# Feed-forward passes split 896/384 and 640/384 tokens, gate casts moved to ScalarE, rotary tables loaded behind the first weights

## What was changed

Four things: the split of tokens over the feed-forward passes, with tiles mapped to the part that holds their last column; rotary tables issued after the first two weight tiles, and GpSimd no longer waiting for them; gate weights issued from ScalarE's queue; the cast of the gates' high part on ScalarE, with the low part shared by GpSimd and VectorE.

```diff
 # input_projection, sync
-            sp.dma_start(cos[:, :, :], ...).then_inc(rope_in, 16)
-            sp.dma_start(sin[:, :, :], ...).then_inc(rope_in, 16)
...
-            each_tile(sp, body)
+            each_tile(sp, body, 0, 1, False)
+            sp.dma_start(cos[:, :, :], ...).then_inc(rope_in, 16)
+            sp.dma_start(sin[:, :, :], ...).then_inc(rope_in, 16)
+            each_tile(sp, body, 1)
 # input_projection, gpsimd
-            pool.wait_ge(rope_in, 32)
 # gated_linear_attention: the eight loads of wg go from sync to scalar, behind wg_zero
+            act.wait_ge(wg_zero, 1)
+            for base in (0, 64):
+                for d in range(2):
+                    act.dma_start(wg[...], t["w_gate"]...).then_inc(load["w"], 16)
+                    act.dma_start(wg[...], t["b_gate"]...).then_inc(load["w"], 16)
 # gated_linear_attention, gpsimd: pairs 0, 2, 4 only
-            for j in range(PAIRS):
+            for j in range(0, PAIRS, 2):
 # scalar, between the logarithms
+            def high_part(j):
+                act.wait_ge(g_done, j + 1)
+                act.copy(ghi[:, 2 * j:2 * j + 2, :], gate[:, j, :]...).then_inc(ghi_done, 1)
 # vector, pairs 1 and 3
-                dve.wait_ge(g_done, j + 1)
-                dve.tensor_copy(ghi[:, 2 * j:2 * j + 2, :], ...).then_inc(ghi_done, 1)
+                if j >= 2 and j % 2 == 0:
+                    dve.wait_ge(ghi_done, j)
+                    dve.tensor_tensor(glo[:, 2 * j - 2:2 * j, :], gate[:, j - 1, :]..., ghi[...], ALU.subtract).then_inc(glo_dve, 1)
 # swiglu
-        passes = [alone(CHUNKS[0]) if last else [[CHUNKS[0], CHUNKS[2]]] * 2, alone(CHUNKS[1])]
+        first_token = N_CTX if last else 0
+        left = T - 3 * P
+        wide = 384 if last else 512
+        passes = [[[(first_token, wide), (first_token + wide, left - first_token - wide)]] * 2, alone((left, 3 * P))]
...
-        group_of = [1 + 3 * k // 2 for k in range(NT)]
+        group_of = [1 + 4 * k // 3 for k in range(NT)]
...
         def tiles_of(p):
-            return [(c, t0 // P + a, columns(p, 1, c).start + a * P) for c, (t0, tn) in enumerate(passes[p][1]) for a in range(tn // P)]
+            parts = passes[p][1]
+            count = sum(tn for _, tn in parts) // P
+            part_of = [next(c for c in range(len(parts)) if columns(p, 1, c).stop >= (a + 1) * P) for a in range(count)]
+            return [(part_of[a], parts[0][0] // P + a, a * P) for a in range(count)]
```

More of the change, by code:

```diff
@@ L637, in _ @@
         def _(sp):
-            sp.dma_start(cos[:, :, :], t["rope_cos"].rearrange("a p n -> p a n")).then_inc(rope_in, 16)
-            sp.dma_start(sin[:, :, :], t["rope_sin"].rearrange("a p n -> p a n")).then_inc(rope_in, 16)
             def body(n, i, s, first):
@@ L644, in body @@
                 sp.dma_start(raw[:, s, :], t["w_in"][layer][bass.ds(n * P, P), :]).then_inc(raw_in[s], 16)
-            each_tile(sp, body)
+            each_tile(sp, body, 0, 1, False)
+            sp.dma_start(cos[:, :, :], t["rope_cos"].rearrange("a p n -> p a n")).then_inc(rope_in, 16)
+            sp.dma_start(sin[:, :, :], t["rope_sin"].rearrange("a p n -> p a n")).then_inc(rope_in, 16)
+            each_tile(sp, body, 1)
         @block.gpsimd
@@ L827, in gated_linear_attention @@
         logits, abs_done, exp_of_abs, log_done = sem("logits"), sem("abs_done"), sem("exp_of_abs"), sem("log_done")
-        g_done, ghi_done, glo_done = sem("g_done"), sem("ghi_done"), sem("glo_done")
+        g_done, ghi_done, glo_pool, glo_dve = sem("g_done"), sem("ghi_done"), sem("glo_pool"), sem("glo_dve")
         min_done = sem("min_done")
@@ L921, in _ @@
                 sp.dma_start(zs[base + GATE_RANK:base + 2 * GATE_RANK, 0:1], proj[rows, T - 1:T]).then_inc(load["z"], 16)
[L922 to L927, removed]
             sp.dma_start(out[:, :, :], proj[T_GV * P:(T_GV + 2) * P, 0:T].rearrange("(i p) n -> p i n", p=P)).then_inc(load["v"], 16)
@@ L970, in _ @@
             pool.wait_ge(zeroed, 2)
-            for j in range(PAIRS):
+            for j in range(0, PAIRS, 2):
                 pool.wait_ge(ghi_done, j + 1)
                 pool.tensor_tensor(glo[:, 2 * j:2 * j + 2, :], gate[:, j, :].rearrange("p (c n) -> p c n", c=2),
-                                   ghi[:, 2 * j:2 * j + 2, :].bitcast(F32), ALU.subtract).then_inc(glo_done, 1)
+                                   ghi[:, 2 * j:2 * j + 2, :].bitcast(F32), ALU.subtract).then_inc(glo_pool, 1)
             def decays(h):
@@ L1042, in distances @@
                     if g == 0:
-                        pe.wait_ge(glo_done, c // 2 + 1)
+                        pe.wait_ge(glo_dve if c // 2 % 2 else glo_pool, c // 4 + 1)
                     piece = DP[:, q % 2, a * w:(a + 1) * w]
@@ L1179, in _ @@
         def _(act):
+            act.wait_ge(wg_zero, 1)
+            for base in (0, 64):
+                for d in range(2):
+                    act.dma_start(wg[base + d * GATE_RANK:base + (d + 1) * GATE_RANK, :, d, :],
+                                 t["w_gate"][layer, d].rearrange("r (h k) -> r h k", h=H)).then_inc(load["w"], 16)
+                    act.dma_start(wg[base + 32:base + 33, :, d, :], t["b_gate"][layer, d:d + 1, :].rearrange("a (h k) -> a h k", h=H)).then_inc(load["w"], 16)
             for j in range(PAIRS):
@@ L1185, in _ @@
                 act.activation(absx[:, j, :], absx[:, j, :], ACT.Exp, scale=-1.0).then_inc(exp_of_abs, 1)
+            def high_part(j):
+                act.wait_ge(g_done, j + 1)
+                act.copy(ghi[:, 2 * j:2 * j + 2, :], gate[:, j, :].rearrange("p (c n) -> p c n", c=2)).then_inc(ghi_done, 1)
             for j in range(PAIRS):
@@ L1188, in _ @@
                 act.activation(absx[:, j, :], absx[:, j, :], ACT.Ln, bias=1.0).then_inc(log_done, 1)
+                if j:
+                    high_part(j - 1)
+            high_part(PAIRS - 1)
             def exponential(g, k):
@@ L1308, in _ @@
                 dve.tensor_tensor(gate[:, j, :], gate[:, j, :], absx[:, j, :], ALU.subtract).then_inc(g_done, 1)
-                dve.wait_ge(g_done, j + 1)
-                dve.tensor_copy(ghi[:, 2 * j:2 * j + 2, :], gate[:, j, :].rearrange("p (c n) -> p c n", c=2)).then_inc(ghi_done, 1)
+                if j >= 2 and j % 2 == 0:
+                    dve.wait_ge(ghi_done, j)
+                    dve.tensor_tensor(glo[:, 2 * j - 2:2 * j, :], gate[:, j - 1, :].rearrange("p (c n) -> p c n", c=2),
+                                      ghi[:, 2 * j - 2:2 * j, :].bitcast(F32), ALU.subtract).then_inc(glo_dve, 1)
             def weigh(g, k):
@@ L2118, in alone @@
             return [[(t0, tn)], [(t0, tn // 2), (t0 + tn // 2, tn // 2)]]
-        passes = [alone(CHUNKS[0]) if last else [[CHUNKS[0], CHUNKS[2]]] * 2, alone(CHUNKS[1])]
+        first_token = N_CTX if last else 0
+        left = T - 3 * P
+        wide = 384 if last else 512
+        passes = [[[(first_token, wide), (first_token + wide, left - first_token - wide)]] * 2, alone((left, 3 * P))]
         WIDTH = sum(tn for _, tn in passes[0][1])
-        normed_tiles = sorted(tt for t0, tn in passes[0][1] for tt in range(t0 // P, (t0 + tn) // P))
+        normed_tiles = list(range(first_token // P, left // P))
         NT = len(normed_tiles)
-        left_tiles = [tt for t0, tn in passes[1][1] for tt in range(t0 // P, (t0 + tn) // P)]
+        left_tiles = list(range(left // P, TILES))
         NL = len(left_tiles)
         all_tiles = normed_tiles + left_tiles
-        group_of = [1 + 3 * k // 2 for k in range(NT)]
+        group_of = [1 + 4 * k // 3 for k in range(NT)]
         raw = sb(nm + "raw", [P, 2, D])
```

## The program it belongs to

```python
p = modulate(h, shift, scale) @ w_in[layer]            # input projection, rotary tables for some heads
g = jax.nn.log_sigmoid(z @ w_gate + b_gate) / 16       # gates of the gated linear attention
u = modulate(h, shift, scale)                          # feed-forward
f = (jax.nn.silu(u @ w_g) * (u @ w_u)) @ w_d           # hidden width 2,816
h = layer_norm(ALPHA * h + gate * f)
```

## Baseline

| | |
|---|---|
| median of 3 runs | 4030.92 us (4027.97 to 4032.74) |
| profiled execution | 4030.76 us, span 4028.9 us |
| PE busy | 3537.6 us, 88% of the span |
| weight loads (PEld) busy | 2917.4 us, 72% |
| POOL / DVE / ACT busy | 1677.6 / 1615.7 / 1438.8 us |
| mean granted TensorE clock | 0.933 of full speed |
| PE waiting for POOL gla_glo before distances (L1046) | 27.6 us in 8 waits |
| PE waiting for DVE gla_XAB before gate logits (L1016) | 10.9 us in 4 waits |
| last tail, DVE for one token tile: L2452 starts at 3992.97, the next tile's L2496 at 3999.73 | 6.8 us |
| its two L2496 | 1.28 us |
| feed-forward matmul 128x512, 128x256: mean of one | 394 ns, 286 ns |

### Its profile

The page is one execution under the profiler, slowest core; times in us unless marked ns, Lnnn a source line. Parts: engine busy times, 40 slices in busy tenths (PEclk is TensorE's granted clock), DMA queues, the critical chain, the costliest instruction groups (busy, mean ns, idle before and its releaser), DMA issues. The chain is left out here.

```text
span 4028.9 us, 54991 instructions
## 1 busy us (share of the span) xinstructions
PE 3537.6 (88%) x21518; PEld 2917.4 (72%) x21518; DVE 1615.7 (40%) x2566; ACT 1438.8 (36%) x2413; POOL 1677.6 (42%) x1108
## 2 busy tenths in 40 slices
PE   6799688698897999999999599597989879999997
PEld 2488578466576888888888488386665668888886
DVE  2103464585573222224433303564955722223324
ACT  2311265585543111113332211275854432222221
POOL 1211153493334444445555211243933345555553
PEclk8899789698998999999999799698999989999998
DMA  8422410231253222222333223312243533333332
GB/s 284 171 82 108 136 29 19 70 72 50 51 163 101 65 66 65 63 63 88 117 100 110 86 89 110 110 41 63 69 144 96 172 103 97 95 94 110 110 100 94
DMA packets 171083, 388.52 MB, mean 96 GB/s; under 512 B 14536, under 2 KB 75048, under 8 KB 170864
## 3 DMA queue, kind: packets, MB, share of 16 engines
q1 hardware_dynamic: 149184, 334.38, 27.2%
q10 hardware_dynamic: 19200, 44.63, 3.0%
q0 software_dynamic: 2480, 6.48, 0.6%
HBM read 319.41 MB, written 66.03 MB: 96 GB/s over the span
## 5 line engine op out<-in xcount | busy, mean ns | idle before, releaser
L2350 POOL TENSOR_TENSOR ffn_wlo<-ffn_raw,ffn_whi 128x1024 fp32r<-128x1024 f32 x264 | 644.5, 2448 | 680.8 <-ACT ffn_whi L2262 680.7
L2262 ACT CAST ffn_whi<-ffn_raw 128x1024 fp32r<-128x1024 f32 x264 | 272.6, 1049 | 879.0 <-PE ffn_acc L127 467.1
L2484 DVE TENSOR_TENSOR ffn_silu<-ffn_up,ffn_silu 128x256 f32<-128x256 f32 (+1 forms) x143 | 75.4, 528 | 946.3 <-PE ffn_up L127 937.0
L125 PE MATMUL ffn_gate<-second_uhi,ffn_whi 128*128 128x256 f32 (+1 forms) x1144 | 375.1, 328 | 42.9 <-POOL ffn_wlo L2350 34.3
L126 PE MATMUL ffn_gate<-second_ulo,ffn_whi 128*128 128x256 f32 (+1 forms) x1144 | 374.4, 327 | 0.0
L127 PE MATMUL ffn_gate<-second_uhi,ffn_wlo 128*128 128x256 f32 (+1 forms) x1144 | 374.1, 327 | 0.0
L125 PE MATMUL ffn_up<-second_uhi,ffn_whi 128*128 128x256 f32 (+1 forms) x1144 | 371.0, 324 | 0.9 <-POOL ffn_wlo L2350 0.9
L126 PE MATMUL ffn_up<-second_ulo,ffn_whi 128*128 128x256 f32 (+1 forms) x1144 | 370.8, 324 | 0.0
L127 PE MATMUL ffn_up<-second_uhi,ffn_wlo 128*128 128x256 f32 (+1 forms) x1144 | 370.4, 324 | 0.0
L2496 DVE TENSOR_TENSOR y<-ffn_acc,y 128x512 f32<-128x512 f32 x360 | 248.3, 691 | 260.3 <-PE ffn_acc L127 260.3
L125 PE MATMUL ffn_acc<-ffn_whi,ffn_hhi 128*128 128x512 f32 x792 | 315.0, 398 | 22.3 <-DVE y L2496 21.0
(11 more groups left out here) (285 smaller groups left out, 7980.1 us busy)
## 6 DMA issues: line engine op xcount, KB each, us to landing
ffn_raw<-w_ffn_dram SPq DMA_DIRECT2D x264, 512.0 KB, 3.6
in_raw<-w_in_dram SPq DMA_DIRECT2D x42, 512.0 KB, 3.6
norm_input_ada_w<-w_ada_dram SPq DMA_DIRECT2D x10, 2048.0 KB, 8.3
swa_ada_w<-w_ada_dram SPq DMA_DIRECT2D x8, 2048.0 KB
proj_scratch<-in_stage ACTq DMA_DIRECT2D x20, 640.0 KB, 2.9
ada_w<-w_ada_dram SPq DMA_DIRECT2D x6, 2048.0 KB
gla_kq<-proj_scratch SPq DMA_DIRECT2D x32, 320.0 KB
local_qhl<-heads_scratch SPq DMA_DIRECT2D x36, 256.0 KB
```

The costliest lines, as they stand in the source:

```text
L125: pe.matmul(out, st_hi, mv_hi, start=start, stop=False)
L2262: act.copy(whi[:, w % 3, :], raw[:, w % 2, :]).then_inc(w_hi, 1)
L2350: pool.tensor_tensor(wlo[:, w % 3, :], raw[:, w % 2, :], whi[:, w % 3, :].bitcast(F32), ALU.subtract).then_inc(w_ready, 1)
L2484: dve.tensor_tensor(sg[:, n % 2, 0:tn], UP[:, n % 2, 0:tn], sg[:, n % 2, 0:tn], ALU.mult).then_inc(mul_done, 1)
```

## Measured

New time over old: 1.0137, so slower.

The changed kernel takes 4086.88 us (median of 4 runs, 4080.78 to 4088.22) against 4030.45 us before (4 runs, 4027.97 to 4032.74): a ratio of 1.0137, 95% interval 1.012 to 1.0155. It is 56 us slower. The profiled execution took 4086.26 us.

What follows compares the result with a forecast made beforehand. TensorE, busy 88% of the span, was taken to bound the kernel. From 4031 us, +48 for feed-forward matmuls, -13 tails, -22 input projections and -20 linear attention gave 4024 us, range 4002 to 4052.

Steps and rivals of the forecast that it cites:

- cost of 48 us of matmuls: Feed-forward, both layers: narrower parts cost +19 us in layer 0 and +26 in layer 1, taken as +48 at the granted clock.
- the tails: End of each feed-forward: three tiles finished instead of four, less VectorE work after the down product moved ahead; -13 us.
- the input projections: Start of each layer: the 48.3 us wait for first weights, behind 2 MB of tables, shortens; -22 us.
- the linear attention: Linear attention: shorter gate weights' wait, tables 5 us earlier, lighter cast chain cutting the 27.6 us gla_glo wait; -20 us.
- the price of narrow parts: Feed-forward matmuls: 192 columns cost about 0.112 us, set by weight load, not 0.093 by columns; 384 columns estimated 0.173.
- The sum over the parts: Feed-forward, per hidden tile product: layer 0 from 1.161 to 1.197 us, +19 us; layer 1 from 0.934 to 0.983, +26.
- 3 for the clock: Feed-forward matmuls: the +19 and +26 us of the two layers were taken as +48 at the granted clock.
- The rival: Feed-forward: fp32r under 256 columns streams at half rate, 192 columns cost 0.173 us, 4153 us total; no separate chance given.
- in the feed-forward it hardly waits: Feed-forward: TensorE hardly waits there, so its cost was summed from distances between matmul starts.
- The gate weights' wait: Linear attention: the 46.3 us wait shortens by some 2 us per layer as two queues issue; part of the -20.

## Review

### Why the prediction was wrong

**Forecast and outcome.** 4024 us were forecast, and 4087 measured. The sum had a cost of 48 us of matmuls in the feed-forward, and gains of 13 at the tails, 22 at the input projections and 20 in the linear attention. The main cause of the outcome is the split of the feed-forward passes: with it put back alone, and everything else of the change kept, the kernel took 4011.2 us, so the split costs 76 us, where the sum had 35. The other parts of the change gained 21 us together, where the sum had 42.

**Right: the price of narrow parts.** Matmuls of 192 columns were to cost 0.112 us, the pace of their weight loads and not of their columns; they stand 0.112 apart, and those of 384 columns 0.173, as estimated. The sum over the parts was right too: the matmuls took 51 us more, of which about 5 are down products that moved out of the last group, so 46 us for the 45 that the forecast had before it added 3 for the clock. The rival, that matmuls of fewer than 256 columns run at half rate, is excluded: 192 columns would then stand 0.173 apart. The Trainium skill, TensorE: Matmul & The Clock Gate, section "LDWEIGHTS (loading the stationary operand)", gives a load as the number of weight columns over 1.2 in ns, which for 128 columns is 107 ns as an estimate; the trace agrees, with 112 ns between starts at 128 and at 192 moving columns.

**Right: the tails.** The last down products and the normalising of the tiles behind them became 19 us shorter, as three tiles are left for the end and not four; less the 5 us that moved, that is 14 for the 13 forecast.

**Wrong, and the largest miss: "in the feed-forward it hardly waits".** The forecast took from the kernel before that TensorE hardly waits in the feed-forward, and kept it for a group that the change makes shorter. Gate and up of a second-pass group shrink from 22.4 to 19.0 us (24 x (2 x 0.227 + 4 x 0.120) and 24 x (2 x 0.1735 + 4 x 0.1115)), while what must happen beside them does not: six weights through load, cast and subtraction in two buffers, and one token tile normalised, in seven groups of layer 0 in place of six and five of layer 1 in place of four. TensorE waited 35 us more in gaps and lost 13 in smaller ones, low clock among them; together 47 us, of which the sum had only the 3 for the clock.

Two things held TensorE up. The first is silu of the first hidden tile, which ScalarE runs behind two square roots of the normalised tile. It starts 16.1 us after the group's first matmul in both kernels, but the matmuls that can run ahead of it shrank from 13.8 to 11.0 us: the wait went from 2.9 to 5.5 us a time, and from 8.6 us in three waits to 29.2 in seven. The second is the sixth weight, whose load waits for one of two buffers. A third load buffer alone brought the changed kernel from 4086.9 to 4064.4 us and took the waits before the down product from 10.9 to 1.4 us. With silu and the casts moved ahead of ScalarE's square roots and normalising, and VectorE's multiply into the middle of its norm chain, it took 4042.4 us, and the same kernel with the old passes 3988.6: the split then costs 54 us, of which 30 are matmuls less tails, 16 are waits and small gaps that stay, and 8 lie in stages whose program is the same. Moving silu with two buffers mostly moved the wait (the 29.2 us for silu went, 18 more came in front of the transposes, and the kernel gained 12). What stays in layer 0, 2.8 us in four groups and 1.5 in three, fits GpSimd's subtraction for the next layer's operand ahead of its weights, as the four are those that follow a group with a normalised tile; that was not tried by itself.

**Mis-sized: the input projections.** 22 us were forecast, 11.6 came (TensorE's waits for the first weights fell from 48.3 to 36.7). The mechanism was right: with the rotary tables loaded behind the first weights, the first weight's cast starts 3.7 us after the load's issue and not 8.6. What the term left out is that the rest of the wait is not the tables': the change of stage ahead of the issue, the cast of 1.04 us and the subtraction of 2.4 stay.

**Half wrong: the linear attention.** 20 us were forecast; 7.5 came, by the lengths of the two layers between projection and feed-forward in the two traces. The ten traces of kernels that share this part of the change lie from 7.5 us under to 2.3 over the one trace of before, 3.7 under in the mean, so the gain is small and its size is open. The gate weights' wait was to shrink by 2 us per layer and grew by 1.9 (46.3 to 50.1 in sum). Their last load is now issued at 468.3 us and TensorE starts at 474.0, 5.7 us later; before it was 475.7 and 476.9, 1.2 us. The two large loads that used to wait behind them (1280 and 576 KB) now run beside them; that the small ones are held up by these fits the times but was not tried alone. The wait for VectorE's part of the logits did fall, from 10.9 to 2.7 us, and that for the gates' low part from 27.6 to 18.9.

### What to carry to other kernels

When a change shortens a stage of the busy engine, lay every chain that runs beside it next to its new length: a wait of nearly nothing says only that the chain all but fitted the old one, and here 3.4 us less per group turned into 47 us of waits and low clock. A smaller last pass saves one tile's tail once and pays for narrower parts in every group. If a wait only moves when the order is changed, look for a second supply that both places share; here the order alone brought 12 us, a third load buffer alone 22, and buffer and order together 44.

### What the runs showed of the hardware

VectorE and GpSimd slow each other, in both kernels alike: VectorE's product of 1024 elements took 3.42 us beside GpSimd's subtractions and 1.23 in the tail of the kernel before, where GpSimd is idle; two subtractions took 5.75 beside it, where one alone takes 2.38. The Trainium skill, SBUF — State Buffer, section "SBUF: two separate sides", says that the two share one pair of ports, which one instruction holds for its whole length if VectorE reads two SBUF inputs. The trace agrees: both lengthen together, and VectorE's statistics, with one input, stay at 0.69 us an instruction. The lengths come out as turns: VectorE's product began 0.08 us behind a subtraction, and 2.38 - 0.08 + 1.23 is 3.53 us, an estimate from the lengths alone, against 3.42 measured.

A wait of 5.5 us cost more than itself: TensorE worked 0.53 of 6 us, for the next 5 us the granted clock was 0.50, the 1.2 GHz level, and 24 matmuls of 192 columns that take 2.7 us at full clock took 5.2.
